# Per-channel shift terms and output gate: from wide products to columns and a diagonal

### What is the reference?

```python
shift, scale, gate = split(silu(c) @ w_mod + b_mod, 3)         # per batch, 2048 each
h_ctx = rms_norm(ctx, norm_g) * (1 + scale_c) + shift_c        # 256 context tokens
h     = rms_norm(x, norm_g)   * (1 + scale) + shift            # 4096 tokens, batch 2
q, k, v, ga, b, cg, hh, gc = split_proj(h @ w_in)
attn = silu(ga) * latent_attention(rope(norm(q)), rope(norm(k)), v, k_ctx, v_ctx)
conv = silu(gc) * (b * short_conv(cg * hh, conv_w))            # width 3, 1024 channels
x = x + gate * (concat([attn, conv]) @ w_out)                  # gate: one number per channel
return rms_norm(x, final_norm_g)
```

### Which lines change?

The addends and the gate are made as columns: the weights are the stationary operand (128 channels at a time), and the two columns of the shift (or of the activated condition) move. A column of 128 results then lies along the partitions. VectorE multiplies a 128x128 identity with four such columns, which gives four diagonal blocks (128x512, f32), and one product of an all-ones stationary with them gives the row in every partition. The bias of the gate moves from a broadcast 1 MB tile with a load of its own into 16 columns of the constants. The scaling of the context tokens moves on VectorE to just behind the products of their sums of squares, and the first `k_add` to behind it.

```diff
-            def bias(b, row, w, *event):
-                acc16(bank(b), lambda kc: sh_bf[:, kc, row:row + 1].broadcast_to([128, 128]),
-                      lambda kc: w[:, kc, :]).then_inc(pe_bias.up(*event))
+            def columns(b, ws, *event):
+
+                for i, w in enumerate(ws):
+                    for c in range(4):
+                        r = acc16(shift_out(b)[:, 4 * i + c, :], lambda kc: w[:, kc, c * 128:c * 128 + 128],
+                                  lambda kc: sh_bf[:, kc, :])
+                r.then_inc(pe_bias.up(*event))
+
+            def spread(b, i, *event):
+
+                e.wait_ge(*vec_bias("diag", i))
+                e.matmul(bank(b), ones_f[:], dshift[i][:].rearrange("p b d -> p (b d)"), start=True,
+                         stop=True).then_inc(pe_bias.up(*event))
...
-            bias(7, 0, wkv, "kv")
-            bias(6, 0, wq[0], "q", 0)
+            columns(6, [wkv], "ck")
+            columns(7, wq, "cq")
+            e.wait_ge(*d_ctx())
             e.wait_ge(*act_h("h", 31))
-            bias(0, 0, wq[1], "q", 1)
-            e.wait_ge(*d_ctx())
             gram(xctx, range(2), 1, "c")
-            e.wait_ge(*vec_bias("v"))
-            bias(7, 1, wkv, "c")
+            spread(0, 0, "kv")
+            spread(6, 1, "c")
+            e.wait_ge(*vec_bias("diag", 3))
+            spread(7, 2, "q", 0)
...
+                if s == 2:
+                    e.wait_ge(*vec_sum("diag", "c"))
+                    spread(1, 3, "q", 1)
...
-                e.wait_ge(*(vec_gate(j - 1) if j else act_qt(7)))
-                acc16(bank(7, 256), lambda kc: s_bf[:, kc, 0:1].broadcast_to([128, 128]),
-                      lambda kc: wgt[:, kc, :]).then_inc(pe_gate.up(j))
+                if j == 0:
+                    e.wait_ge(*act_qt(7))
+                else:
+                    e.wait_ge(*(vec_gate(j - 1) if j % 2 else vec_gate("row", j // 2 - 1)))
+                for c in range(2):
+                    r = acc16(gate_out()[:, c, :], lambda kc: wgt[:, kc, c * 128:c * 128 + 128],
+                              lambda kc: s_bf[:, kc, :])
+                r.then_inc(pe_gate.up(j))
+
+            def gate_spread(c):
+                e.wait_ge(*vec_gate("diag", c))
+                e.matmul(bank(7), ones_f[:], gate_row(c), start=True, stop=True).then_inc(pe_gate.up("row", c))
...
+                    if i in (2, 4, 6) and g == 2:
+                        gate_spread(i // 2 - 1)
...
+                if i == 1:
+                    gate_spread(3)
...
-            k_add(0)
-            token_sums(1, 0, 2, rs_c[:], ("c",), vec_sum("x", 1))
+            e.wait_ge(*pe_gram("c"))
             for kc in range(16):
                 ts(xctx[:, kc, :], xctx[:, kc, :], gm[:, kc, 1:2], ALU.mult).then_inc(vec_cx.up(kc))
+            token_sums(1, 0, 2, rs_c[:], ("c",), vec_sum("x", 1))
+            e.wait_ge(*pe_bias("kv"))
+            e.tensor_copy(out=bias_k[:], in_=bank(0, 256)).then_inc(vec_bias.up("k"))
+            e.tensor_copy(out=bias_v[:], in_=heads(bank(0)[:, 256:512])).then_inc(vec_bias.up("v"))
+            k_add(0)
...
             def gate(j):
                 e.wait_ge(*pe_gate(j))
-                tt(gate_rows(j), bank(7, 256), gate_rows(j), ALU.add).then_inc(vec_gate.up(j))
+                tt(gcol[:, 2 * j:2 * j + 2], gate_out()[:, :, 0], bgate_sb[:, 2 * j:2 * j + 2], ALU.add).then_inc(
+                    vec_gate.up(j))
+                if j % 2:
+                    c = j // 2
+                    e.wait_ge(*vec_gate(j))
+                    tt(gate_row(c).rearrange("p (b d) -> p b d", b=4), ident_f.unsqueeze(1).broadcast_to([128, 4, 128]),
+                       gcol[:, 4 * c:4 * c + 4].unsqueeze(2).broadcast_to([128, 4, 128]), ALU.mult).then_inc(
+                        vec_gate.up("diag", c))
+
+            def gate_copy(c):
+                e.wait_ge(*pe_gate("row", c))
+                e.tensor_copy(out=gate_row(c), in_=bank(7)).then_inc(vec_gate.up("row", c))
```

More of the change, by code:

```diff
@@ L71, in emit @@
     ctxT = din("ctxT", [128, KC * CTX])
-    cst_d = din("cst", [128, 522])
+    cst_d = din("cst", [128, 538])
     w_mod = din("w_mod", [16, 128, KC * 256])
     w_gate = din("w_gate", [8, 128, KC * 256])
-    bgate = din("bgate", [128, D])
     w_in = din("w_in", [5, 128, KC * 512])
@@ L99, in emit @@
         V = fixed("V", [128, NCHUNK, 2, 130], BF16)
-        cst = fixed("cst", [128, 522])
+        cst = fixed("cst", [128, 538])
         cc_sb, bmod_sb, ng_sb = cst[:, 0:32], cst[:, 32:64], cst[:, 64:80]
@@ L104, in emit @@
         xh = cst[:, 490:522].rearrange("p (k n) -> p k n", n=2)
+        bgate_sb = cst[:, 522:538]
         bias_k = fixed("bias_k", [128, 256])
@@ L114, in emit @@
         gm = fixed("gm", [128, 16, 2])
+        gcol = fixed("gcol", [128, 16])
         eps_sb = fixed("eps_sb", [128, 1])
@@ L156, in emit @@
         diag = [at_(f"diag{i}", [128, 4, 128], F32, v0 + 9280 + 2048 * i) for i in range(2)]
+        dshift = [at_(f"dshift{i}", [128, 4, 128], F32, kt0 + 8192 + 2048 * i) for i in range(4)]
         t2k = at_("t2k", [128, 2, 4, 128], F32, SL[6])
@@ L217, in emit @@
         d_wgt = flag("d_wgt", 16)
-        d_gbc = flag("d_gbc", 16)
         d_wo = [flag(f"d_wo{i}", 16) for i in range(4)]
@@ L295, in put_bank, with shift_out, gate_out, gate_row @@
             return ORDER.index(o) % 2
+        def shift_out(b):
+            return bank(b, 16).rearrange("p (c r) -> p c r", r=2)
+        def gate_out():
+            return bank(7, 4).rearrange("p (c r) -> p c r", r=2)
+        def gate_row(c):
+            return gate_bc[:, c * 512:c * 512 + 512]
         def gram_bank(t):
@@ L350, in emit @@
         late = sorted(i for i in end_at if i >= len(steps))
-        def gate_rows(j):
-            return gate_bc[:, j * 256:j * 256 + 256]
         def tensor(e):
@@ L420, in k_put @@
                 if o == 0:
-                    e.wait_ge(*act_bias("q", 1))
+                    e.wait_ge(*vec_bias("v"))
                 elif o == 5:
@@ L424, in k_put @@
                 elif o == 1:
-                    e.wait_ge(*vec_sum("diag", "c"))
+                    e.wait_ge(*act_bias("q", 1))
                 else:
@@ L523, in tensor @@
                     e.wait_ge(*d_xa[(t + 1) % 2](t))
-                    e.wait_ge(*(vec_sum("diag", "x", t - 2) if t > 3 else act_bias("q", 0) if t == 2 else
-                                vec_bias("c")))
+                    e.wait_ge(*(vec_sum("diag", "x", t - 2) if t > 3 else vec_bias("c") if t == 2 else
+                                act_bias("q", 0)))
                     gram(xa[(t + 1) % 2], range(4), gram_bank(t), "x", t)
@@ L648, in tensor @@
                     if j == 0:
-                        e.wait_ge(*(vec_early(n - 1) if n else vec_gate(7)))
+                        e.wait_ge(*(vec_early(n - 1) if n else vec_gate("row", 3)))
                     r = y(blk, c, 8 + j, 7, j == 0, j == 7)
@@ L712, in k_sq @@
                 e.wait_ge(*(vec_ctx("k", 17) if o == "c" else vec_ka(o)))
-                e.wait_ge(*(vec_ks(before(o, 1)) if o != 0 else pe_bias("q", 1)))
+                e.wait_ge(*(vec_ks(before(o, 1)) if o != 0 else pe_bias("cq")))
                 if o == "c":
@@ L805, in scalar @@
                 e.wait_ge(*pe_bias("q", i))
-                e.activation(out=bias_q[:, i * 512:i * 512 + 512], in_=bank(0 if i else 6), func=AF.Copy).then_inc(
+                e.activation(out=bias_q[:, i * 512:i * 512 + 512], in_=bank(1 if i else 7), func=AF.Copy).then_inc(
                     act_bias.up("q", i))
-            e.wait_ge(*vec_sum("c"))
-            root(rs_c[:], rs_c[:], D, "c")
+                if i == 0:
+                    e.wait_ge(*vec_sum("c"))
+                    root(rs_c[:], rs_c[:], D, "c")
             def x_root(t):
@@ L1031, in vector @@
             tt(hH[:], xh, m_sb[:, 0:16, 0:1].broadcast_to([128, 16, 2]), ALU.add).then_inc(vec_halo.up(2))
-            e.wait_ge(*pe_bias("kv"))
-            e.tensor_copy(out=bias_k[:], in_=bank(7, 256)).then_inc(vec_bias.up("k"))
-            e.tensor_copy(out=bias_v[:], in_=heads(bank(7)[:, 256:512])).then_inc(vec_bias.up("v"))
+            for i in range(4):
+                if i % 2 == 0:
+                    e.wait_ge(*pe_bias("cq" if i else "ck"))
+                col = shift_out(7)[:, 4 * i - 8:4 * i - 4, 0:1] if i > 1 else shift_out(6)[:, 0:4, i:i + 1]
+                tt(dshift[i][:], ident_f.unsqueeze(1).broadcast_to([128, 4, 128]), col.broadcast_to([128, 4, 128]),
+                   ALU.mult).then_inc(vec_bias.up("diag", i))
             def k_add(o):
@@ L1117, in q_rot @@
                 tt(rotq[b % 4][:], q, t2q[:], ALU.add).then_inc(vec_q.up("rot", b))
-            k_add(0)
-            token_sums(1, 0, 2, rs_c[:], ("c",), vec_sum("x", 1))
+            e.wait_ge(*pe_gram("c"))
             for kc in range(16):
                 ts(xctx[:, kc, :], xctx[:, kc, :], gm[:, kc, 1:2], ALU.mult).then_inc(vec_cx.up(kc))
```

(25 more changed lines are left out.)

### What did one profiled run look like?

How to read it: one execution, slowest core, us unless ns; L and a number is a source line. 1 busy time by engine, 2 the same in 40 slices (tenths; PEclk the granted TensorE clock), 3 DMA queues, 4 the chain that set the end, 5 groups by cost and what they waited for, 6 DMA issues and landing times.

```text
span 999.9 us, 18033 instructions; the slowest of 8 cores (996.0 to 999.9 us)
## 1 busy us (share of the span) xinstructions
PE 919.4 (92%) x7032; PEld 515.5 (52%) x7032; DVE 369.2 (37%) x619; ACT 476.2 (48%) x647; POOL 50.4 (5%) x66
## 2 busy tenths in 40 slices
PE   1267999999999999999999999999999999999996
PEld 1133454555654445444444545665666666666652
DVE  0111234436898793211222233234431113122236
ACT  1001226444767521010100015898999878778853
POOL 2020000000000000111110111000000000000000
PEclk9667999999999999999999999899999999999998
DMA  9999999993778539975556764832221702020125
GB/s 133 161 168 171 160 165 171 163 170 91 147 138 150 117 56 179 165 115 97 95 94 107 127 106 81 174 83 54 54 54 32 212 2 85 2 85 23 63 85 168
DMA packets 25729, 112.56 MB, mean 113 GB/s; under 512 B 1968, under 2 KB 10160, under 8 KB 17968
## 3 DMA queue, kind: packets, MB, share of 16 engines
q0 software_dynamic: 15456, 78.65, 48.9%
q1 hardware_dynamic: 10192, 32.78, 11.3%
HBM read 177.48 MB, written 12.58 MB: 190 GB/s over the span
## 4 chain that ended last, share of the span: by engine, by line
PE 76%; DMA 9%; DVE 6%; ACT 5%; issue 3%; POOL 0%; DVEq 0%; ACTq 0%; another core or an unknown queue 0%; POOLq 0%
PE PS L574 23%; PE PS L608 12%; PE PS L623 11%; PE PS L594 10%; PE PS L358 10%; DMA wm<-w_mod 9%; PE PS L386 5%; PE PS L410 3%; ACT PT L901 3%; PE PS L378 2%; DVE kraw L934 1%; DVE ssh L943 1%; ACT kraw L732 1%; DVE qraw L934 1%; DVE t2k L934 1%
## 5 line engine op out<-in xcount | busy, mean ns | idle before, releaser
L901 ACT ACTIVATE PT<-PS,smx 128x1024 bf16<-128x1024 f32 x272 | 298.8, 1114 | 55.1 <-PE PS L594 54.4
L574 PE MATMUL PS<-own,wcv 128*128 128x512 bf16 x1024 | 229.0, 378 | 0.0
L608 PEld LDWEIGHTS PS<-V,PT 128*128 128x128 bf16 x2176 | 144.2, 98 | 67.6 <-issue 12.8
L608 PE MATMUL PS<-V,PT 128*128 128x130 bf16 x2176 | 166.1, 220 | 3.6 <-ACT PT L901 1.6
L594 PE MATMUL PS<-qT,KT 128*128 128x512 bf16 x544 | 162.7, 381 | 2.4 <-ACT PT L901 2.0
L574 PEld LDWEIGHTS PS<-own,wcv 128*128 128x128 bf16 x1024 | 98.5, 97 | 117.4
L623 PE MATMUL PS<-wo,mixC 128*128 128x512 bf16 x256 | 87.1, 381 | 5.7 <-DVE xo L934 1.9
L410 PE MATMUL PS<-wkv,xa 128*128 128x512 bf16 x384 | 85.2, 379 | 0.0
L594 PEld LDWEIGHTS PS<-qT,KT 128*128 128x128 bf16 x544 | 51.8, 98 | 51.3 <-issue 8.3
L623 PE MATMUL PS<-wo,mixA 128*128 128x512 bf16 x256 | 66.0, 379 | 0.7 <-DVE mixA L934 0.7
L410 PEld LDWEIGHTS PS<-wkv,xa 128*128 128x128 bf16 x384 | 36.9, 98 | 42.0
(11 more groups left out here) (155 smaller groups left out, 885.8 us busy)
## 6 DMA issues: line engine op xcount, KB each, us to landing
wm<-w_mod POOLq DMA_DIRECT2D x16, 1024.0 KB, 29.5
wcv<-w_conv POOLq DMA_DIRECT2D x8, 2048.0 KB, 17.1
xa<-xT POOLq DMA_DIRECT2D x6, 2048.0 KB, 20.6
wgt<-w_gate POOLq DMA_DIRECT2D x8, 1024.0 KB, 20.3
wo<-w_out POOLq DMA_DIRECT2D x4, 2048.0 KB, 17.8
out<-xo SPq DMA_DIRECT2D x16, 512.0 KB, 3.6
own<-xq POOLq DMA_DIRECT2D x4, 1024.0 KB, 34.7
wq<-w_in POOLq DMA_DIRECT2D x4, 1024.0 KB, 36.8
```

Source lines behind the costliest of these rows:

```text
L574: r = e.matmul(b, w[:, kc, g, :], hT[tt][:, kc, :], start=kc == 0, stop=kc == KC - 1)
L608: r = e.matmul(o_bank(q // 2)[:, q % 2, :], PT[i % 4][:, c * 512 + q * 128:c * 512 + q * 128 + 128], V[:, ch, g, :], start=ch == 0 and q % ...
L901: e.activation(out=PT[i % 4][:], in_=bank2(i % 2 * 2), func=AF.Exp, scale=SM_SCALE, bias=smx[:, 2:3]).then_inc(act_exp.up(i))
```

### How long did it take before?

| | |
|---|---|
| time, median of 3 runs | 1003.71 us (1002.95 to 1064.15) |
| profiled execution | 1001.44 us, span of the slowest core 999.9 us |
| PE busy | 919.4 us, 92% |
| PEld / DVE / ACT busy | 515.5 / 369.2 / 476.2 us |
| chain that ended last | PE 76%, DMA 9%, DVE 6%, ACT 5% |
| spans of the 8 cores | 996.0 to 999.9 us, clock 0.968 to 0.971 |
| DVE, 128x512 f32 with one operand in PSUM | 684 ns in the mean of 32 |
| DVE scaling `xctx`, 16 pieces | 3.21 us in one run, from 223.30 us |

### What was expected?

TensorE was taken as the limit, busy nine tenths of every slice from 200 us on. Shift 5.4 us plus convolution 4.2 made 9.6 us, less 0.5 for VectorE, giving 994.6 us, range 991.5 to 998.5.

### What happened to the run time?

About level: a run takes 0.28% less time than it did.

| | before | after |
|---|---|---|
| time, median of 20 runs each | 1003.47 us | 1000.05 us |
| ratio after/before, 95% interval | | 0.9972 (0.996 to 0.9984) |
| profiled execution, its slowest core | 1001.44, 999.9 us | 1006.18, 1004.5 us |
| PE busy, that core | 919.4 us | 913.5 us |
| PEld / DVE busy, that core | 515.5 / 369.2 us | 516.4 / 383.7 us |

What follows compares the result with a forecast made beforehand.

Steps and rivals of the forecast that it cites:

- the shift's adds: Shift stage: 64 wide products removed save 13.8 us, 192 narrow ones cost 4.8 and four spreads 3.6; 5.4 us less.
- A narrow product costs 25 ns: Shift stage: a run of 32 products 2 wide takes 0.80 us, 25 ns each, with another weight load each time.
- 192 of them cost 4.8 us: Shift stage: 192 products 2 wide, at 25 ns each, stand in place of 64 products 512 wide.
- That the clock holds: Narrow runs: TensorE's clock was 1.00 over a stretch with runs of 32, though these are up to 128 long.
- the way to a slower kernel: Narrow runs lower TensorE's clock; nine bursts, each then 4 us at half speed, cost 18 us: 1012 us; slower by over 2%: 0.02.
- the fourth spread: Shift stage: four spreads are added at 0.9 us each, 3.6 us in all.
- took 0.5 off for VectorE: Key stage: VectorE, busy eight tenths, may not follow the earlier start at once; 0.5 us off the gain.
- The wait for the scaled context: Shift stage: the 0.95 us wait stays about as long; 3.2 us of scaling start behind the sums, three spreads cover 2.7.
- The convolution: Gate in the convolution: eight pieces go from 14.0 to 6.4 us, four spreads add 3.6; about 4.2 us less.
- The start of attention: Gate's last spread falls partly in a gap there; diagonals, 0.7 us of VectorE each, are asked for only several microseconds later.

### Why was the prediction wrong?

The kernel became 2.8 us faster (ratio 0.9972, 0.996 to 0.9984), where 9.1 us were forecast (994.6 us, 991.5 to 998.5). The main cause is that the part of the change on the shift's adds, from which some 5 us were expected, gave 0.6 us: 192 narrow products in a row use up TensorE's instructions faster than they are brought, and its clock falls to half. That stage took 13.9 us, where the sum had 10.4; another 1.3 us went in the key stage behind it. With the gate part alone the kernel had a ratio of 0.9956 to the kernel before, no worse than with both parts; with the run of narrow products cut to 64, wide products behind it, two of the four diagonals and spreads kept and none in the key stage, the ratio was 0.9916: the stage with the narrow products took 12.0 us and the key stage 82.3, where they took 13.9 and 84.5.

- **A narrow product costs 25 ns: right.** The forecast took it from runs of 32. They start every 25 to 27 ns, also at half clock. The Trainium skill, "TensorE: Matmul & The Clock Gate", section on the 56 ns, says that the distance from start to start does not go under about 25 ns however few columns move; the trace agrees.
- **So 192 of them cost 4.8 us: the step that failed.** The rate was read from runs of 32 with 7 us of wide products between them, and carried to a run six times as long, with nothing added for where its instructions come from. On every core TensorE stood for 0.94 to 2.38 us after the 145th, with no releaser. With each product made twice, 384 in a row, it stood three times, 2.35, 3.72 and 1.17 us on one core, 127 to 128 products apart, with a 16 KB packet on the instruction queue ahead of the end of each gap. 256 instructions (128 products with their weight loads) came every 6 to 7.3 us there, while the DMA engines were also busy with the next tile of x, and a run of narrow products spends them in 3.3.
- **That the clock holds: the other half of that step, named as the way to a slower kernel and set aside on a window with runs of 32 at 1.00.** That rival spoke of runs of up to 128; the runs of 64 and 128 stand back to back, 192 in all. The granted clock fell to 0.50 (1.2 GHz), on five of eight cores while the narrow products were still running and on three just inside the gap, and on core 3 rose again only when the gram behind them was done (0.50 from 220 to 224 us, 0.98 from 224 to 228). The narrow products hardly felt it; the 32 products 128 wide behind them took 3.1 us and not 1.8. The gap and this are 3.2 us on core 3, which is most of why the stage took 13.9 us (before 16.7), where the sum had 10.4 (16.7 less 13.8, plus 4.8 and three spreads of 0.9). Only one burst did this, not nine: the runs of the gate, 32 products each with wide ones around, left the clock at 1.00 from 398 to 600 us. The 4 us at half speed for each burst, by which that rival was priced, stand in no row; the one burst that did it was followed by 1.3 us of loss.
- **The order of what follows: a wait that was not looked for.** The sum priced the fourth spread at 0.9 us and took 0.5 off for VectorE. It was put into the key stage, two blocks late (0.86 us itself). ScalarE waited for its row (copied out at 236.1 us on core 3) ahead of its squares of K, and VectorE waited for those squares ahead of scaling its part of the key weights, which TensorE then waited for, 1.36 us. The wait for the scaled context, which was to stay about as long as its 0.95 us, did: 0.85 us on core 3. The stage took 84.5 us in all four kernels with that spread in it and 82.3 in all without it.
- **The convolution: right.** It went from 242.3 to 237.6 us; 14.0 less 6.4 less three spreads is 4.9.
- **The start of attention: priced too low.** The last spread was to fall partly into a gap and the diagonals to be asked for late. The spread took its own 0.94 us and was waited for, 0.86 us, as the diagonal ahead of it took 2.75 us and not 0.7: both of its operands are in SBUF, and GpSimd multiplies `mixC` at the same time (611.4 to 613.7 us on core 3, the diagonal from 611.5 to 614.2). With the gate's columns in PSUM the same product took 0.69 us beside the same GpSimd work. The Trainium skill, "SBUF — State Buffer", section on the two separate sides, tells of a pair of ports that VectorE, with two operands in SBUF, and GpSimd lock against each other for a whole instruction; the trace agrees. Attention took 348.3 us and not 346.7; in two later profiles on one chip it was 345.7 in the kernel before and 348.0 with the 64 narrow products.
- **What stays open.** The kernel with the columns in PSUM lost that wait and was no faster (0.9988, 0.9977 to 0.9998); VectorE waited for loads of x, which are issued at the same point as before, on all eight cores and not on two. The five cores that waited twice (11.1 to 12.0 us) took 348.4 to 350.5 us for attention, the three that waited once 346.4 to 346.9. That speaks for the loads as what takes the gain back, but it was read in one profile and not tried. How much of the loss in the shift stage is the gap and how much the clock was not separated by a run either: both left together when the run was cut to 64, and both stayed when the narrow products were mixed twelve to one with wide ones (0.9978). Nor was it tried whether the pieces of instructions come faster when the DMA engines are free. The time to the first product with the shift differed by 2.3 us between profiles of the same program up to there, so what the change does ahead of that point is open.

### What carries over to other kernels?

A price per instruction read from short bursts holds for short bursts. Before a wide product is traded for many narrow ones, count the instructions in the longest run against the rate at which they are brought (here 256 every 6 to 8 us, with the DMA engines busy), and put real wide work close behind each run. A half-trade, where only the row needed by two streams became columns (64 products in place of 32 wide ones), was worth more than the whole. Part of that is a second lesson: a spread that another engine must copy out ahead of its next work costs more than its own time (0.86 us became 2.2).

### What did the runs show of the hardware?

- TensorE's instructions come by DMA in 16 KB packets, 256 instructions each by the distance of the gaps. In these kernels this shows as "issue" time with no releaser where a run is dense: 0.94 to 2.38 us once in 192 narrow products, up to 4.30 us in 384 (eight cores). The gap keeps its place in the program, behind 161 products of the last key block and the shift, whether 16 or 13 of them are wide.
- The clock falls to 0.50 although TensorE and its weight loads are busy without a break (both busy for all of the microsecond from 217 on core 3, after, with a mean clock of 0.68). With one product 512 wide to twelve that are 2 wide it fell too, but only at the end of a gap or behind it.
- A 128x512 f32 product of VectorE takes 0.69 us with one operand in PSUM and 2.75 to 2.86 us with both in SBUF beside GpSimd's 2.3 us of work.
